# A two-layer hybrid backbone on eight cores: pooling spread over the gates, modulation in other slots, another order in the first layer's head

**Profiler page.** The page is one execution under the profiler, slowest core; times in us unless marked ns, Lnnn a source line. Parts: engine busy times, 40 slices in busy tenths (PEclk is TensorE's granted clock), DMA queues, the critical chain, the costliest instruction groups (busy, mean ns, idle before and its releaser), DMA issues.

```text
span 2437.5 us, 35915 instructions; the slowest of 8 cores (2428.2 to 2437.5 us)
## 1 busy us (share of the span) xinstructions
PE 2122.0 (87%) x12400; PEld 1000.9 (41%) x12400; DVE 1150.6 (47%) x1562; ACT 788.8 (32%) x1141; POOL 897.1 (37%) x929
## 2 busy tenths in 40 slices
PE   1586878879999999999989587787999999999997
PEld 0343533334444444444445353333444434444443
DVE  1567795793336212221266559579333632222226
ACT  1575745222224210011147564622222331101111
POOL 2566651684444231110146436158444410000011
PEclk9897988999999999999999898899999999999999
DMA  9448333133222554223264952512421322222214
GB/s 214 89 90 123 58 68 80 27 71 68 35 51 54 93 105 83 48 54 50 59 154 93 163 133 45 104 26 39 100 35 24 81 44 41 42 35 35 44 31 138
DMA packets 69664, 178.39 MB, mean 73 GB/s; under 512 B 31472, under 2 KB 44528, under 8 KB 60272
## 3 DMA queue, kind: packets, MB, share of 16 engines
q0 software_dynamic: 18544, 95.82, 24.9%
q1 hardware_dynamic: 50944, 80.28, 12.5%
HBM read 236.25 MB, written 35.65 MB: 112 GB/s over the span
## 4 chain that ended last, share of the span: by engine, by line
PE 70%; DVE 11%; issue 7%; ACT 5%; DMA 4%; POOL 1%; SPq 1%; DVEq 0%; ACTq 0%; POOLq 0%
PE ps L791 46%; PE ps L1185 12%; PE ps L1143 4%; PE ps L1125 3%; DMA wp<-wt 2%; DVE wk L1782 2%; DVE ntmp L770 1%; PE ps L688 1%; PE ps L1003 1%; DMA ub<-stg 1%; PE ps L883 1%; DVE wk L1790 1%; DVE rr L1793 1%; DVE sg_t L1716 1%; SPq L2170 1%
## 5 line engine op out<-in xcount | busy, mean ns | idle before, releaser
L791 PE MATMUL ps<-h,wp 128*128 128x512 bf16 x6272 | 1455.3, 387 | 149.2 <-POOL h L711 36.5
L791 PEld LDWEIGHTS ps<-h,wp 128*128 128x128 bf16 x6272 | 612.8, 99 | 924.6 <-issue 242.5
L1934 DVE TENSOR_TENSOR act<-ps,sil 128x512 bf16<-128x512 f32 x176 | 121.4, 692 | 483.2 <-PE ps L791 473.6
L607 POOL DMA_DIRECT2D wp<-wt x120 | 66.9, 558 | 709.1 <-PE ps L791 529.2
L1442 ACT ACTIVATE sil<-ps 128x512 f32<-128x512 f32 x176 | 104.6, 597 | 643.1 <-PE ps L791 643.1
L1185 PE MATMUL ps<-act,wp 128*128 128x512 bf16 x1408 | 305.5, 379 | 4.1 <-DVE act L1934 4.1
L1430 ACT ACTIVATE sg<-ps 128x512 f32<-128x512 f32 x256 | 152.9, 597 | 439.0 <-PE ps L791 308.6
L1872 DVE SCALAR_TENSOR_TENSOR x<-ps,mod,x 128x512 f32<-128x512 f32 x192 | 144.1, 751 | 241.5 <-PE ps L1185 194.1
L1185 PEld LDWEIGHTS ps<-act,wp 128*128 128x128 bf16 x1408 | 137.5, 98 | 171.1 <-issue 5.9
L1852 POOL TENSOR_TENSOR mt<-mt,pr 128x512 f32<-128x512 f32 x96 | 138.0, 1437 | 162.3 <-DVE pr L1827 161.4
L1827 DVE TENSOR_TENSOR pr<-ps,sg 128x512 f32<-128x512 f32 x128 | 88.3, 690 | 141.5 <-ACT sg L1430 73.5
(11 more groups left out here) (149 smaller groups left out, 2152.7 us busy)
## 6 DMA issues: line engine op xcount, KB each, us to landing
wp<-wt POOLq DMA_DIRECT2D x52, 1024.0 KB, 10.8
wp<-wt POOLq DMA_DIRECT2D x48, 512.0 KB, 6.1
x<-xT SPq DMA_DIRECT2D x8, 2048.0 KB, 16.9
wp<-wt POOLq DMA_DIRECT2D x16, 704.0 KB, 7.5
xs<-x SPq DMA_DIRECT2D x4, 2048.0 KB, 8.1
x<-xs SPq DMA_DIRECT2D x4, 2048.0 KB, 14.2
yT<-yb SPq DMA_DIRECT2D x32, 256.0 KB, 2.6
ub<-stg SPq DMA_DIRECT2D x8, 768.0 KB, 11.2
```

The lines of the kernel that those rows point to most:

```text
L791: i = K.pe.e.matmul(K.ps[bank][:], lhsT=wt[:, off + kc * step:off + kc * step + 128], rhs=K.h[:, kc, GS[g]], start=(kc == 0), stop=(kc == ...
L1934: dve.e.tensor_tensor(out=K.ffa[:, jj, GS[g]], in0=K.ps[2 * (u % 2) + 1][:], in1=K.sil[u % 2][:], op=ALU.mult).then_inc(*S["fact"].up((l, ...
```

**Starting point.**

- time, median of 3 runs: 2444.15 us (2439.65 to 2675.14)
- the profiled execution's own time: 2438.73 us
- its span, slowest core: 2437.5 us (cores: 2428.2 to 2437.5)
- granted TensorE clock, mean of a core: 0.96 of full speed
- busy: PE, DVE, ACT, POOL: 2122.0 (87%), 1150.6 (47%), 788.8 (32%), 897.1 (37%) us
- DMA: 178.39 MB, mean 73 GB/s
- chain that ended last: PE 70%, DVE 11%, issue 7%, ACT 5%, DMA 4%, POOL 1%

**Reference program.**

```python
def trunk_layer(x, mod, s0, rows, lb, p):
    sh_m, sc_m, g_m, sh_f, sc_f, g_f = jnp.split(mod, 6, axis=-1)   # mod = silu(c) @ ada_w + ada_b
    h = rmsnorm(x, p["norm_mix_g"]) * (1 + sc_m) + sh_m
    mix, s_final = token_mixers(h, s0, rows, lb, p)
    x = x + g_m * mix
    h = rmsnorm(x, p["norm_ffn_g"]) * (1 + sc_f) + sh_f
    x = x + g_f * swiglu(h, p["ffn_w13"], p["ffn_w2"])
    return x, s_final

def token_mixers(h, s0, rows, lb, p):
    z = h @ p["w_in"]
    a_val, a_gate, q, f_fw, f_bw, i_in, g_out, c_b, c_c, c_x, d_in, merge = jnp.split(z, offsets, axis=-1)
    ...  # y_a: convolution of width 31, LayerNorm; y_b: bidirectional gated scan; y_c: short gated convolution
    u = along_grid(multiscale_pool, d_in, rows, vertical=True)   # window means 2/4/8/16 minus the token
    y_d = jnp.einsum("blgc,gcd->blgd", u.reshape(B, L, POOL_GROUPS, POOL_GC), p["pool_w"])
    y_d = y_d.reshape(B, L, D_MODEL) * p["pool_scale"]
    gates = jax.nn.sigmoid(merge).reshape(B, L, N_BRANCH, D_MODEL)
    merged = gates[..., 0, :] * y_a + gates[..., 1, :] * y_b + gates[..., 2, :] * y_c + gates[..., 3, :] * y_d
    return merged @ p["w_o"], s_final
```

**Change tried.** Three things change. (1) The first four pooling operations are issued ahead of all gates, and after that one operation stands ahead of every second product, so that the 13 reach gate 16 and the 17 run from gate 24 to gate 56. (2) The modulation's blocks 4 to 11 of a layer move to other filler slots, three of them to the last slot of a step, with other buffers and other places of their loads; the load for the second half of the scan's weights moves from step 3 to step 1. (3) In layer 0 the squares of quarter s + 3 come early in step s, their sum on TensorE right behind the forget projection, the rstd behind the logarithm of the forget gates, and the products and affine steps last in the step; the first quarter's squares and sum are made while the first modulation blocks still run, and two loads (A, mod 4) come later.

```diff
--- before.py
+++ after.py
@@ -198,8 +198,8 @@
 A_BUILD = {9: (0, 1), 10: (2, 3), 12: (4, 5), 13: (6, 7), 14: (8, 9), 15: (10, 11), 16: (12, 13), 17: (14, 15, 16, 17), 18: (18, 19), 19: (20, 21),
            20: (22, 23, 24, 25), 21: (26, 27), 22: (28, 29), 23: (30, 31)}
 A_LN, A_TN, A_SILU = 26, 29, 43
-WG_AT = {11: (2,), 13: (3, 4), 15: (5, 6), 17: (7,)}
-MODS = list(zip(range(4, 12), ((-1, 0), (1, 0), (3, 0), (3, 1), (5, 0), (7, 0), (10, 0), (12, 0))))
+WG_AT = {9: (2,), 11: (3,), 13: (4, 5), 15: (6, 7)}
+MODS = list(zip(range(4, 12), ((1, 0), (3, 0), (6, 1), (10, 0), (11, 2), (13, 0), (14, 2), (16, 0))))
 C_IN = {25: (0, 0), 26: (0, 1), 29: (0, 2), 32: (0, 3), 35: (1, 0), 37: (1, 1), 40: (1, 2), 43: (1, 3)}
 C_CONV = {28: (0, 0), 31: (0, 1), 33: (0, 2), 34: (0, 3), 38: (1, 0), 41: (1, 1), 44: (1, 2), 46: (1, 3)}
 C_OUT = {30: (0, 0), 32: (0, 1), 35: (0, 2), 36: (0, 3), 39: (1, 0), 42: (1, 1), 45: (1, 2), 47: (1, 3)}
@@ -254,10 +254,10 @@
     out = [(("mod", 0, b), b, "modmm", (0, b)) for b in range(4)]
     for l in range(L):
         out += [(("V", l), 1, "zv", (l, 7)), (("BA", l, 0), 0, "pg", (l, 7)), (("A", l), 3, "zav", (l, 7)),
-                (("mod", l, 4), 2, "modmm", (l, 4)), (("mod", l, 5), 2, "modmm", (l, 5)), (("mod", l, 6), 2, "modmm", (l, 6)),
-                (("mod", l, 7), 1, "modmm", (l, 7)), (("BA", l, 1), 2, "pg", (l, 15)), (("mod", l, 8), 1, "modmm", (l, 8)),
-                (("mod", l, 9), 1, "modmm", (l, 9)), (("CCX", l), 1, "zcx", (l, 1, 3)), (("mod", l, 10), 0, "modmm", (l, 10)),
-                (("CBD", l), 3, "zd", (l, 1, 3)), (("mod", l, 11), 0, "modmm", (l, 11)),
+                (("mod", l, 4), 2, "modmm", (l, 4)), (("BA", l, 1), 2, "pg", (l, 15)), (("mod", l, 5), 1, "modmm", (l, 5)),
+                (("mod", l, 6), 1, "modmm", (l, 6)), (("CCX", l), 1, "zcx", (l, 1, 3)), (("mod", l, 7), 0, "modmm", (l, 7)),
+                (("mod", l, 8), 0, "modmm", (l, 8)), (("mod", l, 9), 0, "modmm", (l, 9)), (("mod", l, 10), 0, "modmm", (l, 10)),
+                (("mod", l, 11), 0, "modmm", (l, 11)), (("CBD", l), 3, "zd", (l, 1, 3)),
                 (("G", l, 0), 0, "gate", (l, 0, 3, 1)), (("WAB", l), 2, "ybr", (l, 7, 3, 3)), (("G", l, 1), 1, "gate", (l, 1, 3, 1)),
                 (("GD", l), 3, "gate", (l, 1, 3, 3))]
         out += [(("G", l, m), (0, 1, 3)[(m - 2) % 3], "gate", (l, m, 3, 3)) for m in range(2, KC)]
@@ -1057,6 +1057,8 @@
     f, a, b, c, d = stages(s)
     if f is not None:
         pe_F(K, l, f)
+    if l == 0 and s < 1:
+        pe_stat(K, (0, "m"), s + 3)
     if b is not None:
         pe_TR(K, l, b)
     pe_fill(K, l, s, 0)
@@ -1195,17 +1197,15 @@
         if b:
             pe.wait_ge(S["mod"], (0, b - 1))
         pe_modmm(K, 0, b, 4)
+        if b == 1:
+            pe_stat(K, (0, "m"), 0)
     for l in range(L):
         if l:
             pe.wait_ge(S["x_ff"], (l - 1, 1, KC - 1, 3))
-        else:
-            pe_stat(K, (0, "m"), 0)
         K.last, K.used = ({}, []) if l else ({2: ("LN", (0, "m"), 3)}, [])
         for s in range(-2, LAST + 1):
             pe_step(K, l, s)
-            if l == 0 and s < 1:
-                pe_stat(K, (0, "m"), s + 3)
-            elif l and s == -2:
+            if l and s == -2:
                 pe_stat(K, (l, "m"), 3)
         pe_gates(K, l)
         pe_wo(K, l)
@@ -1324,6 +1324,8 @@
             act.wait_ge(S["kp"], (l, a - 2))
             act.wait_ge(S["kn"], (l, a - 2))
         act.e.activation(out=K.em_t[a % 2][:], in_=K.sg_t[a % 2][:], func=AF.Exp, scale=-1.0).then_inc(*S["em"].up((l, a)))
+    if l == 0 and s < 1:
+        act_squares(K, (0, "m"), s + 3)
     if b is not None:
         act.wait_ge(S["tr"], (l, b))
         if b >= 2:
@@ -1348,6 +1350,8 @@
             act.wait_ge(S["scan"], (l, f - 1))
         act.e.activation(out=K.lf_t[:], in_=K.sg_t[f % 2][:], func=AF.Ln, scale=K.omlt[:, l, dr * 2 + p:dr * 2 + p + 1],
                          bias=K.lbt[:, l, dr * 2 + p:dr * 2 + p + 1]).then_inc(*S["lnf"].up((l, f)))
+    if l == 0 and s < 1:
+        act_rstd(K, (0, "m"), s + 3)
     if d is not None and second(d):
         act.wait_ge(S["osum"], (l, d))
         if d != 4:
@@ -1378,13 +1382,9 @@
             act.wait_ge(S["zv"], (l, i))
             act.e.activation(out=K.v_tm[:, 2 * i:2 * i + 2, :].rearrange("p a b -> p (a b)"), in_=K.ps[K.bank[("V", l, i)]][:], func=AF.Copy).then_inc(
                 *S["vtm"].up((l, i)))
+    if l == 0 and s < 1:
+        act_affines(K, (0, "m"), s + 3)
     act_fill(K, l, s, 2)
-
-
-def act_norm(K, tag, g):
-    act_squares(K, tag, g)
-    act_rstd(K, tag, g)
-    act_affines(K, tag, g)
 
 
 def act_quarters(K, tag):
@@ -1406,14 +1406,13 @@
     act.wait_ge(S["lb1"], 0)
     act.e.activation(out=K.lbt[:, 1, :], in_=K.lbt[:, 1, :], func=AF.Sigmoid).then_inc(*S["lb2"].up(0))
     act.wait_ge(S["lb3"], 0)
+    act_squares(K, (0, "m"), 0)
+    act_rstd(K, (0, "m"), 0)
+    act_affines(K, (0, "m"), 0)
     for l in range(L):
-        if l == 0:
-            act_norm(K, (0, "m"), 0)
         for s in range(-2, LAST + 1):
             act_step(K, l, s)
-            if l == 0 and s < 1:
-                act_norm(K, (0, "m"), s + 3)
-            elif l and s == -2:
+            if l and s == -2:
                 act_rstd(K, (l, "m"), 3)
                 act_affines(K, (l, "m"), 3)
         for i in range(8):
@@ -1675,6 +1674,8 @@
                             in1=apx(K.e1[a % 2][:, endc:endc + 1], [[128, 4], [32, 4], [0, 32]]), op=ALU.mult).then_inc(*S["kh"].up((l, a)))
     for mb in mod_place(l, s, 0):
         dve_mod(K, *mb, K.bank[("mod",) + mb])
+    if l == 0 and s < 1:
+        square(K, dve, "dve", (0, "m"), s + 3, 5)
     if b is not None:
         dve_states(K, l, b)
     if c is not None and second(c):
@@ -1725,6 +1726,8 @@
             dve.wait_ge(S["cmm"], (l, 31))
         dve.e.scalar_tensor_tensor(out=K.ob_out[:, JOBS[d][0], sl], in0=K.r_t[:], scalar=cp(K, f"hng{l}", JOBS[d][0], 1), in1=K.sgl[d % 2][:], op0=ALU.mult, op1=ALU.mult).then_inc(
             *S["ob"].up((l, d)))
+    if l == 0 and s < 1:
+        dve_nt(K, (0, "m"), s + 3, range(KC))
     dve_fill(K, l, s, 1)
     dve_fill(K, l, s, 2)
 
@@ -1803,11 +1806,11 @@
     dve.wait_ge(S["uc"], (l, 1, 3))
     dve.wait_ge(S["ua"], (l, 3, 1))
     pool0, pool1 = pooling_steps(K, l, 0), pooling_steps(K, l, 1)
+    for _ in range(4):
+        next(pool0)
     for n, (m, g, j) in enumerate(G_ORDER):
-        if n < 24:
-            next(pool0, None)
-        else:
-            next(pool1, None)
+        if n % 2 == 0:
+            next(pool0 if n < 24 else pool1, None)
         key = (l, m, g, j)
         yb = K.ps[2 * (n % 3)]
         if m < 2 and j == 0:
@@ -1908,18 +1911,16 @@
                 dve.e.tensor_tensor(out=K.cw[:, l, ch, i:i + 1], in0=cp(K, f"ccw{l}", ch * 3 + 2 * (i % 2), 1), in1=mp(K, "fs" if i < 2 else "ctx"), op=ALU.mult).then_inc(
                     *S["cw"].up((l, ch, i)))
     dve.wait_ge(S["cw"], (L - 1, 1, 3))
+    square(K, dve, "dve", (0, "m"), 0, 5)
     for b in range(4):
+        if b == 3:
+            dve_nt(K, (0, "m"), 0, range(NTMP))
         dve_mod(K, 0, b, 4)
+    dve_nt(K, (0, "m"), 0, range(NTMP, KC))
     for l in range(L):
-        if l == 0:
-            square(K, dve, "dve", (0, "m"), 0, 5)
-            dve_nt(K, (0, "m"), 0, range(KC))
         for s in range(-2, LAST + 1):
             dve_step(K, l, s)
-            if l == 0 and s < 1:
-                square(K, dve, "dve", (0, "m"), s + 3, 5)
-                dve_nt(K, (0, "m"), s + 3, range(KC))
-            elif l and s == -2:
+            if l and s == -2:
                 dve_nt(K, (l, "m"), 3, range(KC))
         dve_gates(K, l)
         dve_quarters(K, l, "wo", (l, "f"))
@@ -2039,6 +2040,10 @@
     gp, S = K.gp, K.S
     for t in K.keys:
         gp.e.memset(t[:].rearrange("p a b -> p (a b)"), 0.0).then_inc(*S["zero"].up(l))
+
+
+def pool_ones(K, l):
+    gp, S = K.gp, K.S
     for t in K.T:
         gp.e.memset(t[:, 0, :], 1.0).then_inc(*S["ones"].up(l))
 
@@ -2049,21 +2054,29 @@
     if s < 2:
         x_free(K, gp, l, s + 2)
     if s == -2:
-        pool_zero(K, l)
+        if l:
+            pool_zero(K, l)
+        pool_ones(K, l)
     if s == 1:
         for o in (0, 47):
             gp.e.memset(apx(K.stg[:, 0, 0, 0, o:o + 1], [[48, 256]]), 0.0).then_inc(*S["apad"].up(l))
+    if l == 0 and s < 1:
+        pool_squares(K, (0, "m"), s + 3)
     if a is not None:
         pool_tables(K, l, a)
         pool_keys(K, l, a)
     if b is not None:
         pool_states(K, l, b)
+    if l == 0 and s < 1:
+        pool_affines(K, (0, "m"), s + 3)
+        if s < 0:
+            pool_load(K, ("A", 0) if s == -2 else ("mod", 0, 4))
     for i in range(3):
         pool_fill(K, l, s, i)
     if s == 9:
         pool_cpad(K, l)
-    for key in {-1: [("mod", l, 5)], 1: [("mod", l, 6), ("mod", l, 7)], 3: [("BA", l, 1), ("mod", l, 8)], 5: [("mod", l, 9)], 7: [("CCX", l)], 8: [("mod", l, 10)],
```

(19 more changed lines are left out.)

**Forecast.** TensorE was taken to set the end, computing or waiting for one of three things. Gates 38, head 15 and modulation slots 9, less 4 us back, gave 58 us off 2444: 2386 us, between 2362 and 2414 us.

**After the run.** Faster: a run takes 3.3% less time than it did.

| | before | after |
|---|---|---|
| time, median | 2441.9 us | 2359.38 us (2357.88 to 2708.12) |
| ratio, 95% interval | | 0.9665 (0.9643 to 0.9687) |
| span of the profiled execution, slowest core | 2437.5 us | 2356.7 us |
| busy: PE, DVE, ACT, POOL | 2122.0, 1150.6, 788.8, 897.1 us | 2117.4, 1147.4, 788.3, 894.6 us |
| granted clock, mean of a core | 0.96 | 0.96 |

In some executions of either kernel one die has a lower clock and all of it is longer; the ratios leave those out. The change is faster by 3.35%, about 82 us, where 58 us had been forecast and 2362 us had been the lower end of the range. The engines ran the same instructions (12400 matmuls in both), each engine's busy time shrank by less than 0.3%, and the clock stayed as it was: what went is nearly all waiting.

The account below looks back on a forecast made before the run.

Parts of the forecast that it names:

- The pace and the slack: Gates: two products and one pooling operation need 4.2 us against 4.3 us; only the widest, 3.6 us, run over, absorbed by banks.
- The size of the gates' term: Gates of both layers: TensorE's idle time of about 39 us goes with the pooling spread out; 38 us taken off.
- four stretches: Gates before: TensorE busy 45.66 of 55 us, 32.67 of 40, 50.09 of 60 and 27.79 of 40.
- a little more: Gates behind 515 us: TensorE idle time beyond the about 39 us read for the two layers, given no number.
- Four operations ahead of the gates: Ahead of the first gate: four pooling operations move into idle time of VectorE; part of the gates' 38 us.
- The modulation slots: Modulation: new slots leave most loads two steps of lead; 6 us off, 3 us in the second layer, 4 us back.
- 4 us back: Modulation at a step's end: loads that now wait for it hold GpSimd up, costing 4 us.
- the wait of 13.0 us: One modulation waited 12.97 us for weights; only 6 us taken, as the convolution behind needs data landing about then.
- The head: Head: each step loses only its serial squares, sum and rstd, about 5 us, three times: 15 us off.
- the step of 25.3 us: Head before: a step from 79.50 to 104.80 us, with an 8.9 us wait for the affines at its end.
- a few us: Head: the first quarter may start this much earlier, but its weights land late all the same.
- The rival to the slower side: Modulation loads with one step of lead land late, eight of sixteen: 104 us, about 2490 us; chance of slower 0.03.

**Why the prediction was wrong: the right mechanism in the gates, sized from stretches that ended too early.**

The main cause of the measured gain is the pace of the pooling in the gates. In the kernel before, VectorE had a pooling operation ahead of each product of 0.7 us (in layer 0 two copies of 1.2 us, the others 2.3 to 3.6 us, besides the memset that opens each half), 13 and then 17 times in a row, while TensorE makes a gate in 2.16 us. So TensorE waited for VectorE. With the new placing of these operations alone, the stretch from first to last product of the gates fell from 295.3 to 267.5 us in each of the two layers, 55.6 us together, and the kernel took 0.9775 of the time before, about 55 of the 82 us. VectorE in the gates of layer 0, before:

```profile
446.84 2.27 DVE L1793 TENSOR_TENSOR rr<-rr,wk 64x2048 f32<-64x2048 f32 x1
449.04 0.67 DVE L1827 TENSOR_TENSOR pr<-ps,sg 128x512 f32<-128x512 f32 x1
449.64 3.62 DVE L1782 TENSOR_TENSOR wk<-wk 128x2880 f32<-128x2880 f32 x1
453.18 0.68 DVE L1827 TENSOR_TENSOR macc<-ps,sg 128x512 f32<-128x512 f32 x1
```

and after:

```profile
424.60 2.27 DVE L1796 TENSOR_TENSOR rr<-rr,wk 64x2048 f32<-64x2048 f32 x1
426.80 0.67 DVE L1830 TENSOR_TENSOR pr<-ps,sg 128x512 f32<-128x512 f32 x1
427.50 0.69 DVE L1830 TENSOR_TENSOR macc<-ps,sg 128x512 f32<-128x512 f32 x1
428.11 3.15 DVE L1785 TENSOR_TENSOR wk<-wk 128x2880 f32<-128x2880 f32 x1
431.17 0.68 DVE L1830 TENSOR_TENSOR pr<-ps,sg 128x512 f32<-128x512 f32 x1
432.62 0.69 DVE L1830 TENSOR_TENSOR pr<-ps,sg 128x512 f32<-128x512 f32 x1 [0.77 <-POOL macc L1855]
```

Before, no row has idle time in front of it: VectorE sets the pace, 4.1 us for a product and the operation of 3.62 us. After, two products share an operation, and VectorE comes to wait again.

Point by point:

- **The pace and the slack.** The prediction set two products and one operation, 4.2 us, against TensorE's 4.3 us for two gates, and held that the banks would absorb the widest operations. That was right: TensorE was busy for 51.3 of 51.3 us and 17.3 of 17.3 us up to the 33rd product.
- **The size of the gates' term, the step that failed.** The prediction took 38 us off for TensorE's idle time in the gates and 55.6 us went, the largest miss in its sum. The idle time had been read from four stretches, 420 to 515 us and 1600 to 1700 us. They did not reach to the ends of the dense runs of pooling. The windows of the kernel before, cut at the products (first to 25th, to 33rd, to 41st and a little, to the last), show what was missed:

```profile
424.40:486.50 62.10, 52.77 (x240) 22.61 (x239) 48.17 (x38) 14.33 (x24) 38.30 (x18) 1.00 0.15 26
486.50:512.50 26.00, 19.50 (x87) 7.95 (x85) 25.94 (x17) 5.38 (x9) 25.15 (x9) 1.00 0.23 41
512.50:553.40 40.90, 31.28 (x140) 13.04 (x141) 32.33 (x25) 8.96 (x15) 28.70 (x14) 1.00 0.46 128
553.40:719.70 166.30, 165.70 (x768) 74.95 (x766) 55.76 (x79) 47.16 (x79) 77.40 (x65) 1.00 0.18 33
...
1589.00:1884.30 295.30, 270.76 (x1231) 118.92 (x1229) 162.19 (x156) 75.84 (x127) 169.62 (x104) 0.99 0.23 45
```

  and of the kernel after, all the gates of layer 0:

```profile
409.30:676.80 267.50, 266.01 (x1231) 119.94 (x1229) 151.04 (x153) 75.85 (x127) 168.84 (x104) 1.00 0.26 50
```

  The third stretch alone had 9.6 us of idle time, called "a little more" in the prediction and counted as nothing. Over all the gates TensorE idled 26.05 and 24.54 us before, 50.6 us together, of which the four stretches had caught 38.8 us; after, 3.0 us are left. So the idle time fell by 47.6 us. The other 8.0 us are no idle time in the records: the same 1231 matmuls of a layer count 269.25 and 270.76 us as busy before and 266.01 and 266.03 us after, with a granted clock of 1.00 in layer 0 and 0.99 in layer 1 before. The safe reading is the schedule: 24 gates at 2.16 us are 51.8 us and took 62.1 us; the next 8 took 26.0 us against 17.3 us after.
- **Four operations ahead of the gates.** They were counted as helping, and they do, but little: with them ahead and the rest still dense the gates fell only to 292.1 us a layer, and the kernel took 0.9976 of the time before. With one operation at every second product and none ahead they fell to 271.5 us (0.9808 of the time), and the 3.0 us that TensorE then waited for the pooling's result at gate 24 are most of what the early start saves (4.0 us in layer 0).
- **The modulation slots.** Forecast: 9 us off, for fewer waits for weights, and 4 us back. With the new slots, buffers and loads of the modulation as the only change, the first product of layer 1 came 15.5 us earlier and the kernel took 0.9932 of the time before. Two steps failed. Layer 1 was given 3 us, from no row; it had two such waits, 21.1 us together, of which 1.8 us were left. And in layer 0 the convolution behind the wait of 13.0 us was expected to wait for its own data, so that only 6 us would go; it hardly did, and 10.6 us went at once. About half of the 34.1 us of waits in both layers was given back in small waits in later steps, most of it in step 12, which became 6.9 and 7.8 us longer; which of the moved blocks or loads costs this stays open. That loads waiting at a step's end would hold GpSimd up was not what cost it there: GpSimd's load there took 0.59 us, and GpSimd then waited 1.7 us for ScalarE's exponentials before that step's tables.
- **The head.** Forecast: 5 us in each of three steps, 15 us. The new head with its later loads is worth 7 to 9.5 us by the traces; its end moved by 13.5 us, of which 3 us belong to the modulation block that left it. That block also stood in the step of 25.3 us that the forecast was sized from: with the slots alone this step was 21.7 us. From one forget projection to the next the three steps took 19.8, 21.7 and 24.9 us with the slots alone and 21.0, 19.0 and 22.3 us with the new head too, so the first became 1.2 us longer and the other two 2.7 and 2.6 us shorter, not 5 us each; and the first projection came 6.3 us earlier. That it would come only "a few us" earlier, because its weights land late, was right in its cause: it waited 11.61 us for them. One reason for the short gain is shown in part: GpSimd's four squares now ran beside VectorE's product of two SBUF tensors, which took 5.02 us and not 0.69 us, and held up VectorE's own square and with it the sum, for which TensorE waited 0.92 and 1.68 us in the two steps. With the squares moved behind GpSimd's tables the product took 0.69 us again, but the sum then waited for the squares and the kernel took 2368.45 us (one execution) against 2359.38 us. So the contention is shown, and also that lifting it in this way costs more than it gives; what else keeps the steps long stays open.
- **The rival to the slower side** (modulation loads with one step of lead land late, 104 us) did not come: with the full change all modulation loads behind the head cost TensorE 2.8 us in layer 0 and 1.8 us in layer 1.

The parts add: 55.6 + 15.5 + 7 to 9.5 us are 78 to 81 us, with 79.7 us between the two traces at the last addition to x. (The head's 9.5 us are a difference to the full change, so that end of the sum fits by itself.) Against the forecast the gates gave 17.6 us more, the slots 10.5 us more than the 5 us left of them, and the head 5.5 to 8 us less: slots and head nearly cancel, which is luck, and most of the miss is that of the gates.

**What to carry to other kernels.**

Where a helper engine's extra work is put between the results that TensorE waits for, compare its time for extra work plus result with TensorE's time for one unit; if it is longer, a run of such units is bound by the helper, and what it costs is found by counting units times pace from the first to the last of the run, not from the idle time of a convenient window. Spread the extra work so that each pair or triple of units fits, and start it early only as far as its first reader needs it. Count a wait in every layer before giving it a price, and before moving work to the front of a step see which two engines will then read SBUF side by side.

**What the runs showed of the hardware.**

- Four GpSimd squares of 128x512 fp32 (4.03 us) stretched a VectorE product of two SBUF tensors from 0.69 us to 5.02 us in two of two instances; with the squares moved away it took 0.69 us in both. The product outlasted all four squares, not only one. The Trainium skill's page "SBUF — State Buffer", in "SBUF: two separate sides", says that the one that starts first holds the shared ports for its whole instruction; in the rows the product's start, 93.45 us, lies before that of the first square, 93.89 us, and yet the product was the long one, so here the trace does not agree as it stands: the recorded start is not the moment at which the ports are taken, or is too rough on GpSimd, or the order is not decided by it. Which, no run here shows.
- GpSimd is slowed too. In the gates before, one of its sums into `macc` took 3.31 us while a pooling operation ran on VectorE (at 426.99 us) and 1.27 us where none did (at 469.34 us). Its sums into `merged` from `macc`, beside the dense pooling before, took 3.26 us each, and 2.06 us with the pooling spread; those from `mt`, which the spread pooling now reaches, went from 1.42 to 1.79 us. GpSimd's busy time in the gates of layer 0 stayed the same, 169.56 and 168.84 us: in total it gained nothing. Lines view of GpSimd, before and after:

```profile
L1852 POOL TENSOR_TENSOR merged<-macc,pr 128x512 bf16<-128x512 f32 x16 | 51.7, 3258 | 3.1 <-DVE pr L1829 3.1
```

```profile
L1855 POOL TENSOR_TENSOR merged<-macc,pr 128x512 bf16<-128x512 f32 x16 | 32.6, 2060 | 3.5 <-DVE pr L1832 3.5
```
